# Two MoE tails, two stretches of an attention layer and three early weight loads are rearranged in a two-layer decoder step

## What was changed

Five things are different.

In **`down` and `scatter`** of both layers, the matmuls of half 0 of each pair of units now come before those of half 1, and at the end of half 0 a new semaphore `down_half` lets ACT start on that half. Behind the last pair the scatter takes half 0 of the three tiles first, then half 1 (`step`), and its first output waits for the low part of half 0 alone. The stores of the results wait for the half that is added last.

In **`ffn_front`**, the copy of the logits (LT) comes before the reciprocal, the first `low_part` behind the routing chain; the second one goes from there into `moe`, behind `build_gather(0)`, and the first gather waits there for both later ones.

In **`samples`**, the two calls of `prompt_scores` become one, on a block-diagonal copy of the keys (CKD: two key/value heads side by side, zeros elsewhere). In the last round, turns use banks 4 and 5 alternately, and the first two head pairs of the prompt's attention start: scores, maxima, and the exponentials of pair 0, from a class `PromptHeads` that `attend_prompt` uses too. SP loads the first half of `w_o` at the end of its queue there.

In **`attend_prompt`**, the scores use banks 0, 1, 2, 7 and the projections bank 3. SP loads the second half of `w_o`, then units 4, 8 and 9 of layer 1 (their slots lie in words that this stage does not use), then the router's rows.

In **layer 1's MoE**, the front loads units 0, 1, 2, 3, 5, and `moe` goes on with 6, 7 and 10.

The diff, cut to its core:

```diff
-    WO = 34384
+    WO = tuple(40528 + k * D for k in range(4)) + tuple(34384 + k * D for k in range(4))
...
-EARLY = 5
...
+PRELOADED = (4, 8, 9)
+EARLY = (0, 1, 2, 3, 5)
...
-                for n in range(EARLY):
+                for n in EARLY:
                     load_unit(sp, I, M, layer, n)
...
+            dve.wait_ge(columns, 1)
+            V.tensor_copy(LT, ps[0][:, 0:TOK]).then_inc(lt_ready, 1)
             dve.wait_ge(rooted, 1)
             V.reciprocal(stat[:, 12:12 + NT], stat[:, 8:8 + NT]).then_inc(scale_in, 1)
             dve.wait_ge(scale_in, 1)
-            dve.wait_ge(columns, 1)
-            V.tensor_copy(LT, ps[0][:, 0:TOK]).then_inc(lt_ready, 1)
-            low_part(nc, dve, M, R, high, 0, low)
             dve.wait_ge(logits, 1)
...
-            low_part(nc, dve, M, R, high, 1, low)
+            low_part(nc, dve, M, R, high, 0, low)
...
-                    if n == 0 and i == 2:
-                        pe.wait_ge(lowest, 1)
+                    if n == 0 and i + part == 2:
+                        pe.wait_ge(lowest, i)
...
+        def step(p, m):
...
-                for c in range(NF):
-                    n = UNITS * p + KD + 2 * (c // 2)
-                    if c % 2 == 0:
-                        pe.wait_ge(unit_in[n % RING], landings(n))
-                        pe.wait_ge(unit_in[(n + 1) % RING], landings(n + 1))
+                for m in range(NF // 2):
+                    n = UNITS * p + KD + 2 * m
+                    pe.wait_ge(unit_in[n % RING], landings(n))
+                    pe.wait_ge(unit_in[(n + 1) % RING], landings(n + 1))
                     for half in range(2):
-                        for x in range(2):
-                            last = pe.matmul(ps[3 + half][x * CAP:(x + 1) * CAP, :],
-                                             HT[:, x, c % 2, (c // 2) * CAP:(c // 2 + 1) * CAP],
-                                             RW[:, (n + x) % RING, c % 2, half * 512:(half + 1) * 512],
-                                             start=(c == 0), stop=(c == NF - 1))
-                            if half == 1 and c % 2:
-                                last.then_inc(used, 1)
+                        for c in range(2):
+                            for x in range(2):
+                                last = pe.matmul(ps[3 + half][x * CAP:(x + 1) * CAP, :],
+                                                 HT[:, x, c, m * CAP:(m + 1) * CAP],
+                                                 RW[:, (n + x) % RING, c, half * 512:(half + 1) * 512],
+                                                 start=(m + c == 0), stop=(m + c == NF // 2))
+                                if half == 1 and c == 1:
+                                    last.then_inc(used, 1)
+                        if half == 0 and m == NF // 2 - 1:
+                            last.then_inc(down_half, 1)
             def scatter(p, m):
-                t, half = divmod(m, 2)
+                t, half = step(p, m)
                 rows = TILE_ROWS[t]
+                if p == PAIRS - 1 and m == NT:
+                    pe.wait_ge(yl, 2 * p + 2)
                 if m == 0:
-                    pe.wait_ge(yl, 2 * p + 2)
+                    pe.wait_ge(yl, 2 * p + (2 if p < PAIRS - 1 else 1))
                     pe.wait_ge(st_ready, p + 1)
                     pe.wait_ge(xs, gathered_by(min(p + 1, PAIRS - 1)))
...
-                act.wait_ge(used, UNITS * (p + 1))
+                act.wait_ge(down_half, p + 1)
                 act.wait_ge(ws, 2 * p + 2)
                 reach(act, scattered, NM * p)
                 for half in range(2):
+                    if half:
+                        act.wait_ge(used, UNITS * (p + 1))
                     A.activation(YP[:, half, 0, :], ps[3 + half][:, :], ACT.Copy, scale=WS[:, p % 2:p % 2 + 1])\
                         .then_inc(yh, 1)
...
-                    t, half = divmod(m, 2)
+                    t, half = step(p, m)
...
             build_gather(0)
-            low_part(nc, dve, M, R, None, NT - 1, lowest)
+            for i in range(1, NT):
+                low_part(nc, dve, M, R, None, i, lowest)
...
+def load_output_weights(sp, I, M, part):
+    rows = I["w_o"][0].rearrange("(k p) n -> p k n", p=P)[:, 4 * part:4 * part + 4, :]
+    sp.dma_start(view(M, Map.WO[4 * part], 4, D), rows).then_inc(M["wo_late" if part else "wo_in"], 16)
...
+    BANKS = (0, 1, 2, 7)
...
+            if n >= 4:
+                pe.wait_ge(self.masked, 2 * (n - 3))
+            pe.matmul(self.ps[self.BANKS[n % 4]][:, 0:2 * K], self.QR[pp, j, h, t * P:(t + 1) * P], self.KT[pp, :, j, 0:K],
+                      start=True, stop=True).then_inc(self.score, 1)
...
+        def turn_bank(b, q):
+            return 5 if b == NSEQ - 1 and q % 2 else 4
...
+            sp.wait_ge(hidden, 2 * len(HIDDEN_HERE))
+            load_output_weights(sp, I, M, 0)
...
+                turns = ps[turn_bank(b, q)]
...
-                if 4 * b + q:
+                if b == NSEQ - 1 and q == 1:
+                    pe.wait_ge(pneg, 1)
+                elif b == NSEQ - 1 and q:
+                    pe.wait_ge(copied, 4 * b + q - 1)
+                elif 4 * b + q:
                     pe.wait_ge(copied, 4 * b + q)
...
-            def prompt_scores(par):
...
+            def prompt_scores():
+                pe.wait_ge(gelu, 2 * NSEQ)
+                pe.wait_ge(blocked, 2)
+                rows = ps[5][:, :].rearrange("p (t j r h c) -> p t j r h c", t=2, j=2, r=2, h=HPG)
                 for t in range(2):
-                    for hd in [x for x in range(NH) if x // HPG % 2 == par]:
-                        j, h, at = hd // HPG // 2, hd % HPG, (t * NH + hd) * CHUNK
-                        r = slice(par * HD, (par + 1) * HD)
-                        last = pe.matmul(ps[5][:, at:at + NCP], QN[r, j, h, t * P:(t + 1) * P], CKP[r, j, 0:NCP],
-                                         start=True, stop=True)
+                    for j in range(2):
+                        for h in range(HPG):
+                            last = pe.matmul(rows[:, t, j, :, h, :], QN[:, j, h, t * P:(t + 1) * P], CKD[:, j],
+                                             start=True, stop=True)
                 last.then_inc(pscore, 1)
...
+                if i == ROUNDS[-1]:
+                    pe.wait_ge(masked, 4 * NSEQ - 2)
+                    prompt.scores(pe, 0)
+                    pe.wait_ge(expd, 4 * NSEQ - 3)
+                    prompt.scores(pe, 1)
...
-                if i == NSEQ:
-                    prompt_scores(1)
...
+                if i == ROUNDS[-1]:
+                    prompt.exps(act, 0)
...
+                dve.wait_ge(rdone, 2)
+                for par in range(2):
+                    r = slice(par * HD, (par + 1) * HD)
+                    V.tensor_copy(CKD[r, :, par, 0:NCP], CKP[r, :, 0:NCP]).then_inc(blocked, 1)
...
+                    prompt.before(dve, 0)
                     prompt_weights()
+                    prompt.before(dve, 1)
...
-            sp.dma_start(WO, I["w_o"][0].rearrange("(k p) n -> p k n", p=P)).then_inc(wo_in, 16)
+            load_output_weights(sp, I, M, 1)
+            for n in PRELOADED:
+                load_unit(sp, I, M, 1, n)
```

202 lines of the change are left out of this document (109 added, 93 removed).

## The computation

```python
def hmoe(xn, r_group, r_expert, w_gu, w_down):
    ...
    comb = jnp.sum(jax.nn.one_hot(eid, N_EXPERTS, dtype=jnp.float32) * wts[..., None], axis=1)
    for e in range(N_EXPERTS):
        gu = x2 @ w_gu[e]
        hdn = jax.nn.silu(gu[:, :D_EXPERT]) * gu[:, D_EXPERT:]
        y = y + comb[:, e:e + 1] * (hdn @ w_down[e]).astype(jnp.float32)

def nsa_mix(xn, qpos, ctx, w_qg, q_norm, w_o):
    ...
    s = jnp.einsum('bghtd,bgnd->bghtn', qn_g, ctx['ck']).astype(jnp.float32) * SCALE
    p_cmp = masked_softmax(s, ctx['cend'][None, :] <= qpos[:, None])
    o_cmp = jnp.einsum('bghtn,bgnd->bghtd', p_cmp.astype(ctx['cv'].dtype), ctx['cv'])
    idx = select_blocks(p_cmp, qpos, ctx['ksb'].shape[2])
    o_sel = sel_attend(qr_g, idx, qpos, ctx['ksb'], ctx['vsb'])
    ...
    o = (gates[:, :, 0, :, None] * from_groups(o_cmp).astype(jnp.float32)
         + gates[:, :, 1, :, None] * from_groups(o_sel).astype(jnp.float32)
         + gates[:, :, 2, :, None] * from_groups(o_win).astype(jnp.float32))
    return o.astype(xn.dtype).reshape(B, T, N_HEADS * HEAD_DIM) @ w_o

def trunk(x, pos, pool_prev, kv_past, win_prev, params):
    for layer in range(DEPTH):
        ...
        h = h + hmoe(rms_norm(h, norm_ffn[layer]), router_group[layer], router_expert[layer],
                     w_gate_up[layer], w_down[layer])
```

## Baseline

| | us |
|---|---|
| median of 3 executions (1054.03 to 1057.02) | 1054.05 |
| the profiled execution | 1058.02 |
| its span, first to last instruction | 1055.8 |
| PE busy in the span | 974.8 (92%) |
| DVE / ACT busy | 341.8 / 274.5 |
| mean granted clock of PE | 0.947 |

### Its profile

How to read it: one execution, slowest core, us unless ns; L and a number is a source line. 1 busy time by engine, 2 the same in 40 slices (tenths; PEclk the granted TensorE clock), 3 DMA queues, 4 the chain that set the end, 5 groups by cost and what they waited for, 6 DMA issues and landing times. The chain is left out here.

```text
span 1055.8 us, 14599 instructions
## 1 busy us (share of the span) xinstructions
PE 974.8 (92%) x5576; PEld 528.3 (50%) x5577; DVE 341.8 (32%) x958; ACT 274.5 (26%) x594; POOL 22.2 (2%) x79
## 2 busy tenths in 40 slices
PE   3999999999998999879999999589986999999996
PEld 2876333343334444478767777456544333333333
DVE  2243022312223132810454452447526022312223
ACT  1131211121112111402556651346423211121111
POOL 0000000000000000210000000000000000000000
PEclk9999999999998999959999995789997999999998
DMA  9984999999998535388188460120019999999994
GB/s 327 368 326 161 370 409 408 409 409 409 409 409 296 199 130 215 121 198 277 50 259 278 134 210 22 54 112 2 1 63 396 409 409 409 409 409 409 409 410 189
DMA packets 94167, 287.56 MB, mean 272 GB/s; under 512 B 12224, under 2 KB 17728, under 8 KB 93063
## 3 DMA queue, kind: packets, MB, share of 16 engines
q1 hardware_dynamic: 93231, 282.92, 70.7%
q10 hardware_dynamic: 864, 3.67, 0.9%
HBM read 279.55 MB, written 15.50 MB: 279 GB/s over the span
## 5 line engine op out<-in xcount | busy, mean ns | idle before, releaser
L922 PE MATMUL bank<-arena 128*64 128x512 f32 x1024 | 241.0, 601 | 1.8 <-DMA arena<-in_w_gate_up 1.8
L922 PEld LDWEIGHTS bank<-arena 128*64 128x64 f32 x1024 | 65.7, 136 | 132.1 <-issue 126.1
L963 PE MATMUL bank<-arena,moe_hiddenT 128*64 128x512 f32 x512 | 113.8, 596 | 1.6 <-DMA arena<-in_w_down 1.6
L1129 DVE TENSOR_TENSOR residual<-bank,residual 128x512 f32<-128x512 f32 (+1 forms) x96 | 65.9, 688 | 59.2 <-PE bank L985 59.1
L1107 DVE TENSOR_TENSOR moe_hidden<-moe_silu,bank 128x256 f32<-128x256 f32 x32 | 13.5, 421 | 194.0 <-ACT moe_silu L1048 194.0
L985 PE MATMUL bank<-moe_down_parts,moe_scatter 128*128 128x512 f32 (+1 forms) x192 | 70.3, 459 | 4.5 <-DVE moe_down_parts L1120 4.5
L1048 ACT ACTIVATE moe_silu<-bank 128x256 f32<-128x256 f32 x32 | 12.3, 383 | 221.0 <-PE bank L922 220.9
L963 PEld LDWEIGHTS bank<-arena,moe_hiddenT 128*64 128x64 f32 x512 | 35.6, 137 | 66.0 <-issue 65.7
L273 PE MATMUL bank<-arena 128*128 128x256 f32 x192 | 48.1, 412 | 19.8 <-DMA arena<-in_pages_raw 17.0
L1120 DVE SCALAR_TENSOR_TENSOR moe_down_parts<-bank,moe_slot_weight,moe_down_parts 128x512 fp32r<-128x512 f32 x32 | 22.6, 747 | 108.5 <-ACT moe_down_parts L1066 108.5
L985 PEld LDWEIGHTS bank<-moe_down_parts,moe_scatter 128*128 128x128 f32 (+1 forms) x192 | 29.5, 181 | 54.0 <-issue 23.7
(11 more groups left out here) (321 smaller groups left out, 1153.8 us busy)
## 6 DMA issues: line engine op xcount, KB each, us to landing
arena<-in_w_gate_up SPq DMA_DIRECT2D x128, 1024.0 KB, 18.4
arena<-in_w_down SPq DMA_DIRECT2D x64, 1024.0 KB, 18.5
arena<-in_pages_raw SPq DMA_DIRECT2D x44, 256.0 KB, 3.9
arena<-in_pages_sel SPq DMA_DIRECT2D x32, 256.0 KB, 3.6
upper_b<-in_pages_sel SPq DMA_DIRECT2D x32, 256.0 KB, 3.5
out_new_win_sample<-in_state_win SPq DMA_DIRECT2D x1, 8064.0 KB
arena<-in_w_kv SPq DMA_DIRECT2D x3, 2048.0 KB, 21.1
arena<-in_cmp_w_rows SPq DMA_DIRECT2D x4, 1024.0 KB, 7.7
```

Of the source, the lines that this page charges most:

```text
L922: last = pe.matmul(ps[e % 2][g * CAP:(g + 1) * CAP, :], XS[:, k, x * CAP:(x + 1) * CAP], w[:, :, g, :], start=(k == 0), stop=(k == KD - 1))
L963: last = pe.matmul(ps[3 + half][x * CAP:(x + 1) * CAP, :], HT[:, x, c % 2, (c // 2) * CAP:(c // 2 + 1) * CAP], RW[:, (n + x) % RING, c % 2 ...
L1129: V.tensor_tensor(hv, scatter_bank(p, m)[0:rows, :], hv, ALU.add).then_inc(added, 1)
```

## Measured

The edit saved 2.6% of the run time.

The changed kernel takes 1027.24 us (median of 4 executions, 1025.81 to 1031.6); the kernel before takes 1055.47 (now 4 executions, 1054.03 to 1057.02). The ratio is 0.974 (95% interval 0.970 to 0.978), a gain of 28.2 us where 28.4 was forecast.

A forecast was written before the change was run, and what follows sets the result against it. PE bounds layer 1's MoE and most of the prompt's attention; elsewhere idle PE or a low clock costs time. Seven gains, 2.3 + 7.7 + 3.2 + 9.5 + 0.2 + 3.4 + 2.1 = 28.4, off 1054.05 give 1025.7 us; range 1019.5 to 1036.5.

The forecast's parts named there:

- Term 1: Layer 0's MoE tail: scatter starts directly at the last down's end, project comes equally earlier; gain 2.3 us (2.0 to 2.6).
- Term 2: Round 8 of the samples: one batch of compressed scores instead of two, one copy gap of 0.68; gain 7.7 us (5.4 to 8.9).
- X: Length of round 8's single batch of 32 records: 4.7 us, the middle of 3.5 and 5.84.
- first rival: Round 8 of the samples: the clock stays full, 4.8 us more gained, time 1020.9; chance 0.11.
- Term 3: Last round of the samples: early head pairs fill PE's idle time, turns alternate two banks; gain 3.2 us (0.4 to 4.5).
- Term 4: Start of the prompt's attention to first projection's end: two head pairs done, half of w_o loaded; gain 9.5 us (8.0 to 9.8).
- rival of a low clock into the prompt's attention: From the samples' end into the prompt's attention the clock is at half: total gain 17.7, time 1036.3 us; chance 0.13.
- the slower one: The whole prompt's attention runs at half clock, costing up to 63 us more, 1089; chance 0.04.
- Term 5: Layer 1's front: first gather table 0.8 us earlier, mostly given back waiting for the second low_part; gain 0.2 (-0.3 to 0.9).
- Term 6: Layer 1's MoE: three units loaded earlier remove PE's five waits for weights; gain 3.4 us (2.4 to 3.6).
- rival (slots not free): Layer 1's weight stream loses over 4 us to slots not free, so preloading removes no wait: 1029.1 us; chance 0.06.
- Term 7: Layer 1's MoE tail: adds end 2.3 us earlier, outputs queue a little; gain 2.1 us (1.7 to 2.5).

The follow-up runs named there:

- the old order's profile: The changed kernel with down, scatter, ACT's first copies and the stores ordered as in the kernel before, both layers: 1027.99 us, ratio 0.976.
- The old order's 256.7: The changed kernel with DVE's router steps ordered as in the kernel before, both layers: 1027.95 us; 256.7 is last projection to last down.
- the two experiments: The changed kernel without the three early units, 1031.36 us; the kernel before with those three units alone, 1051.54 us, ratio 0.9954.

## Review

### Why the prediction was right, point by point

**Term 1 (layer 0's tail, 2.3): the mechanism was right, part of the gain did not last.** The two profiles do differ by 2.3. But the old order's profile shows 1.3 of it as the wait's own price and the rest as the clock's. And the clock took its turn later: in after it falls shortly before project begins, and its first matmuls run at half,

```profile
336.90:341.90 5.00, 5.00 (x18) 0.50 0.79 263
```

which costs 1.0 in project (107.6 from its first matmul to the load of the key rows, 106.6 before). In nine of the eleven profiles with the new tail this time is 107.5 to 108.0, in the three with the old one 106.6 to 106.8. Net, the tail of layer 0 is worth 0.4 to 1.3. "Project comes earlier by the same" was the step that failed. The other 1.4 of the missing 2.0 between project and round 8 is not the change's: the key and value rows came back from memory 8.1 after their load was issued in the profile of before, and 9.5 or 9.6 in every other profile, that of the kernel before with the early units among them. The rounds of the samples in between win 0.5 back.

**Term 2 (7.7; 5.4 to 8.9) and the rest of round 8.** One batch went, as forecast, and the copy's 0.68 held: turn 1 starts 0.67 behind turn 0, of which PE is idle for 0.25, and the norm's sums fill the rest. The batch took 3.75 or 3.76 in six of the profiles with one batch and 6.12 to 6.17 in two, with the same code, so X of 4.7 was a middle that no profile has. Gain: 9.5 with the short form, 6.4 with the long one (8.71 from the batch to turn 1). In this profile the clock was also back at 1.00 by 640, 2.7 more before the last round: in time that is nearly the first rival, which forecast 4.8 over the forecast and got 1.8 + 2.7 = 4.5, although the clock did not stay full (0.57 in 632:634). So forecast and first rival were, roughly, not two outcomes but two kinds of execution of one kernel, and a chance of 0.11 for the rival was too low.

The reason given for the rival was the Trainium skill, page "TensorE: Matmul & The Clock Gate", section "Why this matters for your kernels": no drop as long as there are no idle gaps. The batch issued twice speaks against it (0.98, then 0.50, busy 2.00 of 2.00), and the measurement decides. What makes the clock fall, and why at different points of the same code, no run here settles.

**Term 3 (3.2): the size was right, a step of it was not.** 3.1 in the profiles, but the filled idle has no part in it: turn 0 starts 5.1 behind the round's first transpose in the kernel before, in the change and with the heads back in attend_prompt (661.18 to 666.26, 647.79 to 652.86, 648.79 to 653.86), since DVE's scales are what it waits for. Nor did the filling keep the clock up in this profile (3.63 for 16 records; in the profile without the early units they took 2.05). What gains is the second bank. No run takes it out by itself, but with it and without the heads the round takes 15.0 instead of 20.0 (1.0 of it by the clock of the values and what follows, 4.0 instead of 4.9). And with the clock low in both, in the profile with the router's old order, the turns take 6.1 up to the start of their last matmul (652.36 to 658.49) instead of 9.0 (666.26 to 675.29). Its first two turns are this row:

```profile
652.36 3.79 PE L1891 MATMUL bank<-arena 128*128 128x128 f32 x16 [0.77 <-DVE arena L2178]
```

That the size came out at 3.1 is partly luck: with the same code the round took 15.3 (without the early units), 16.85 (here) and 19.5 (the router's old order), so the gain runs from 0.5 to 4.7 with the clock, about the range of 0.4 to 4.5 that was forecast. The heads take 1.8 back, by the exponentials ahead of ACT's last copy, and behind that copy they cost nothing (14.8). The heads pay in term 4.

**Term 4 (9.5).** 9.8; 7.53 to the end of the first projection, to 0.01 the same in every profile with early heads. The parts were the rows of a later round at the full clock, and no wait took their place. The rival of a low clock into the prompt's attention did not show, nor did the slower one: 1.00 from 664.6 on.

**Term 5 (0.2).** In this pair of profiles the chain came 1.3 earlier, not 0.8: the spill landed before DVE was done, so the block's end was DVE's. Then the first ten records of the gather took 5.4 instead of 4.5, 0.43 of it the wait for the second low_part; PE's timeline before, then after:

```profile
803.70 4.54 PE L904 MATMUL bank<-moe_gather,ffn_x_parts 128*128 128x512 f32 x10 [2.61 <-DVE moe_gather L1099]
```

```profile
776.12 2.07 PE L919 MATMUL bank<-moe_gather,ffn_x_parts 128*128 128x512 f32 x4 [2.61 <-DVE moe_gather L1120]
778.63 2.93 PE L919 MATMUL bank<-moe_gather,ffn_x_parts 128*128 128x512 f32 x6 [0.43 <-DVE ffn_x_parts L698]
```

The old order's 256.7 against 256.5 is the 0.2 forecast, well inside what other profiles differ by.

**Term 6 (3.4).** 3.1 in the pair of profiles, 3.6 and 3.8 in the two experiments; the last unit's margin is 4.7 where 4.3 was worked out, and one unit alone leaves the 0.4 of waiting that the arithmetic gives. The rival (slots not free) did not show.

**Term 7 (2.1; 1.7 to 2.5): mis-sized, 1.3.** The adds end 5.1 behind the last down, as forecast (5.4). The stores were the step that failed: they all wait for the second half, and the last of them takes 5.0 to the end instead of 3.7, where the forecast had left 0.2 for that. Storing by halves brings the end to 9.1 behind the last down, near the 9.3 that had been forecast.

In sum, from profile to profile every term but the second lies within 1.0 of its forecast. That the total fits as well owes something to balance: what term 1 lost in project and term 7 missed, 1.8 together, stands against the 2.7 that round 8's clock gave. And that the medians differ by 28.2, within 0.2 of the forecast, is luck too, where the executions of the change alone run from 1025.8 to 1031.6 and the two profiles lie 32.0 apart.

### What to carry to other kernels

Before moving a block of small work out of an engine's way, ask what it covers: here a batch that looked like pure cost hid a wait of 2.25 us. Where PE's granted clock swings from one execution to the next, a gain of 1 to 4 us is read from the stretch in several traces, set beside others in which the clock did the same, and not from medians of a few executions or from one trace, which can be that of the slowest. And a store that waits for the last of its parts is worth splitting as soon as the parts themselves finish early.

### What the runs showed of the hardware that was not expected

The granted clock fell at different points of the same code: in round 8, with the same instructions ahead of it, about 1 us into the batch in two profiles and at its end or up to 8 us behind it in six, and from the batch on the stages differ by up to 4.2 us (36.7 and 40.8 from the batch to attend_prompt). It fell without idle time (the batch twice) and, in one profile, stayed at 1.00 through an idle time of 2.26 (the old order of down, layer 0). A matmul of 32 columns on 128 rows costs the same 0.117 us a record as one of 15 columns on 64 rows (3.76 and 3.74 for 32). And the same load of key and value rows was back 8.1 us after its issue in one profile and 9.5 or 9.6 in thirteen.
